# Casts of expert weights spread over four stages, rows cleared four to a run between the value loads, and two sets of gathered weights

## The edit

- The casts of the ten PRE experts (30, one matrix each) were all issued in stage A; now 21 are issued in A, five in G and four in B.
- The stores that clear XB were 78 of one block of 128 rows, all before the value loads of stage B in SyncE's queue; now they are 20 of up to four blocks, of which six stand before the value loads, six between them and eight behind.
- w_in is laid out by the host in the order in which it is loaded, one contiguous run to a partition and column group. The constants are loaded in order of need, some of them at tile 5 and some in stage M, and the first waits name only what they need.
- The gathered weights have two sets of buffers in place of one; a block's three gathers are issued together, two blocks ahead. The output buffers of the overflow block go from three to two.

```diff
+WIN_COLS = ((1536, 1568), (256, 512), (512, 1024), (2080, 2592), (2592, 3104), (0, 256), (1024, 1536), (1568, 2080))
...
-    w_in = din("w_in", [D, INW])
+    w_in = din("w_in", [128, 8 * INW])
...
+    CAST_A = (5, 7, 8, 9, 10, 11, 12, 13, 14, 15, 16, 17, 18, 19, 20, 21, 22, 23, 25, 27, 29)
+    CAST_G = (1, 4, 7, 10, 13)
+    CAST_B = (5, 15, 25, 35)
+    CAST_C = ()
...
-        OVW = W0 - 2 * 6144
-        assert OVW >= ROUT
+        OVW = W0 - 3 * 6144
+        assert W0 - 2 * 6144 >= ROUT and OVW >= ME2 + NTO * (XW // 2)
+        wgo, wuo, wdo = [], [], []
         AR.off = OVW
-        wgo = sb("wgo", [128, 8, 512], BF16)
-        wuo = sb("wuo", [128, 8, 512], BF16)
-        wdo = sb("wdo", [128, 4, D], BF16)
+        for i in range(2):
+            wgo.append(sb("wgo%d" % i, [128, 8, 512], BF16))
+            wuo.append(sb("wuo%d" % i, [128, 8, 512], BF16))
+            wdo.append(sb("wdo%d" % i, [128, 4, D], BF16))
...
-        yso = [sb("yso%d" % i, [128, D]) for i in range(NYB)]
+        yso = [sb("yso%d" % i, [128, D]) for i in range(2)]
...
         def sp_const(e):
-            for i in range(3):
-                sp_x(e, i)
+            sp_x(e, 0)
+            e.dma_start(out=n1bc, in_=vecs[0:1, :].partition_broadcast(128)).then_inc(c_n1, 16)
+            sp_x(e, 1)
             e.dma_start(out=cm, in_=cmat).then_inc(c_sp, 16)
+            e.dma_start(out=wz, in_=wz_d).then_inc(c_sp, 16)
             e.dma_start(out=vc, in_=vcol).then_inc(c_sp, 16)
             e.dma_start(out=cst, in_=cs_t).then_inc(c_sp, 16)
-            e.dma_start(out=wz, in_=wz_d).then_inc(c_sp, 16)
-            e.dma_start(out=n1bc, in_=vecs[0:1, :].partition_broadcast(128)).then_inc(c_sp, 16)
-            e.dma_start(out=n2bc, in_=vecs[1:2, :].partition_broadcast(128)).then_inc(c_sp, 16)
-            e.dma_start(out=fnbc, in_=vecs[2:3, :].partition_broadcast(128)).then_inc(c_sp, 16)
-            e.dma_start(out=gnbc, in_=vecs[3:4, 0:512].partition_broadcast(128)).then_inc(c_sp, 16)
-            e.dma_start(out=rbbc, in_=rb_d[0:1, :].partition_broadcast(128)).then_inc(c_sp, 16)
-            e.dma_start(out=wr, in_=wr_d.rearrange("(c p) n -> p c n", p=128)).then_inc(c_sp, 16)
-            e.dma_start(out=rvec, in_=rvec_d).then_inc(c_sp, 16)
-        C_SP = 176
+            sp_x(e, 2)
+        C_SP = 64
+
+        def sp_const_late(e):
+            e.dma_start(out=n2bc, in_=vecs[1:2, :].partition_broadcast(128)).then_inc(c_late, 16)
+            e.dma_start(out=gnbc, in_=vecs[3:4, 0:512].partition_broadcast(128)).then_inc(c_late, 16)
+            e.dma_start(out=rbbc, in_=rb_d[0:1, :].partition_broadcast(128)).then_inc(c_late, 16)
+            e.dma_start(out=wr, in_=wr_d.rearrange("(c p) n -> p c n", p=128)).then_inc(c_late, 16)
+            e.dma_start(out=rvec, in_=rvec_d).then_inc(c_late, 16)
+        C_LATE = 80
 
         def pool_const(e):
+            def columns(k, done):
+                c0, c1 = WIN_COLS[k]
+                o = 8 * sum(b - a for a, b in WIN_COLS[:k])
+                e.dma_start(out=wtile[c0].rearrange("p c n -> p (c n)"), in_=w_in[:, o:o + 8 * (c1 - c0)]).then_inc(done, 16)
+
             e.dma_start(out=identb, in_=cmat[:, 0, :]).then_inc(c_pool, 16)
-            e.dma_start(out=band, in_=band2.rearrange("k p n -> p k n")).then_inc(c_pool, 16)
-            e.dma_start(out=trib, in_=tri_d).then_inc(c_pool, 16)
-
-            w_v = w_in.rearrange("(c p) n -> p c n", p=128)
-            for c0, c1 in ((1536, 1568), (256, 512), (512, 1024)):
-                e.dma_start(out=win[:, :, c0:c1], in_=w_v[:, :, c0:c1]).then_inc(c_win, 16)
-            for c0, c1 in ((2080, 2592), (2592, 3104)):
-                e.dma_start(out=win[:, :, c0:c1], in_=w_v[:, :, c0:c1]).then_inc(c_win2[0], 16)
-            for c0, c1 in ((0, 256), (1024, 1536), (1568, 2080)):
-                e.dma_start(out=win[:, :, c0:c1], in_=w_v[:, :, c0:c1]).then_inc(c_win2[1], 16)
-
-            e.memset(zxf, 0.0).then_inc(c_zx, 1)
-            e.wait_ge(c_zx, 1)
-            e.memset(zxf[:, 512:513], 4.0 * OWN).then_inc(c_zx, 1)
+            for k in range(3):
+                columns(k, c_win)
+            for k in range(3, 5):
+                columns(k, c_win2[0])
+            for k in range(5, 8):
+                columns(k, c_win2[1])
+            e.dma_start(out=band, in_=band2.rearrange("k p n -> p k n")).then_inc(c_band, 16)
...
-            e.wait_ge(c_sp, C_SP)
-            e.wait_ge(c_pool, 48)
-            e.wait_ge(c_dve, 1)
+            e.wait_ge(c_pool, 16)
...
+            e.wait_ge(c_n1, 16)
             xnorm(0)
             xnorm(1)
+            e.wait_ge(c_sp, C_SP)
+            for h in range(4):
+                ins = e.tensor_copy(out=maskFB[:, h, :], in_=cm[:, 1 + h // 2, :])
+            ins.then_inc(c_dve, 1)
...
-        def cast(e, m0, m1):
-
-            for m in range(m0, m1):
-                k, t = m // 3, m % 3
-                if t < 2:
-                    e.dma_start(out=(WGS, WUS)[t][k], in_=(ewg, ewu)[t][PRE[k]].rearrange("(p c) n -> p (c n)", c=8)).then_inc(c_pre, 16)
-                else:
-                    e.dma_start(out=WDS[k], in_=ewd[PRE[k]]).then_inc(c_pre, 16)
+        NCA, NCG, NCB = len(CAST_A), len(CAST_A) + len(CAST_G), len(CAST_A) + len(CAST_G) + len(CAST_B)
+
+        def cast(e, m, done):
+            k, t = m // 3, m % 3
+            if t < 2:
+                e.dma_start(out=(WGS, WUS)[t][k], in_=(ewg, ewu)[t][PRE[k]].rearrange("(p c) n -> p (c n)", c=8)).then_inc(done, 16)
+            else:
+                e.dma_start(out=WDS[k], in_=ewd[PRE[k]]).then_inc(done, 16)
...
-                if 4 <= n < NTW:
-                    cast(e, 3 * len(PRE) * (n - 4) // (NTW - 4), 3 * len(PRE) * (n - 3) // (NTW - 4))
+                if n in CAST_A:
+                    cast(e, CAST_A.index(n), c_pre)
...
+                if n == 5:
+                    sp_const_late(e)
...
+                if k in CAST_G:
+                    cast(e, NCA + CAST_G.index(k), c_pre)
...
+        NZ = (NROW + 511) // 512
+
+        def empty_rows(e, k0, k1):
+            for k in range(k0, k1):
+                n = min(4, (NROW - 512 * k) // 128)
+                e.dma_start(out=XB[512 * k:512 * k + 128 * n, :].rearrange("(p a) c -> p (a c)", a=n),
+                            in_=zx[:, 0:n * (XW // 2)]).then_inc(c_zero, 16)
+
         def sp_B(e):
 
 
             e.wait_ge(c_zx, 2)
-            for blk in range(NROW // 128):
-                e.dma_start(out=XB[blk * 128:(blk + 1) * 128, :], in_=zx).then_inc(c_zero, 16)
+            empty_rows(e, 0, 6)
             for u in range(16, 24):
                 _, r4, s0 = units[u]
                 if u == 16:
                     e.wait_ge(p_U, N1)
                 if u == 20:
+                    empty_rows(e, 6, 12)
                     e.wait_ge(p_U, N1 + 24)
                 for k in range(2):
                     r = 4 * (s0 + k) + r4
                     j = 4 * (u - 16) + 2 * k
                     e.dma_start(out=vall[:, j:j + 2, :], in_=VS.rearrange("(n d) c -> d n c", d=16)[r, :, :].rearrange("(k p) c -> p k c", p=128)).then_inc(ld_v[2 + (u - 16) // 4], 16)
-            e.wait_ge(c_zero, 16 * (NROW // 128))
+            empty_rows(e, 12, NZ)
+            e.wait_ge(c_zero, 16 * NZ)
...
+            e.memset(zxf, 0.0).then_inc(c_zx, 1)
+            e.wait_ge(c_zx, 1)
+            e.memset(zxf[:, :, 512:513], 4.0 * OWN).then_inc(c_zx, 1)
             for idx in range(2 * NIT):
                 if by_pool(idx):
+                    if idx // 4 in CAST_B:
+                        cast(e, NCG + CAST_B.index(idx // 4), c_pre)
...
+            e.wait_ge(d_wrow, 2)
+            e.wait_ge(a_rt, 2)
+            e.memset(wgo[0], 0.0).then_inc(d_ov, 1)
+            e.memset(wuo[0], 0.0).then_inc(d_ov, 1)
+            e.memset(wdo[0], 0.0).then_inc(d_ov, 1)
...
-            e.memset(wgo, 0.0).then_inc(pl_ov, 1)
-            e.memset(wuo, 0.0).then_inc(pl_ov, 1)
-            e.memset(wdo, 0.0).then_inc(pl_ov, 1)
+            e.memset(wgo[1], 0.0).then_inc(pl_ov, 1)
+            e.memset(wuo[1], 0.0).then_inc(pl_ov, 1)
+            e.memset(wdo[1], 0.0).then_inc(pl_ov, 1)
...
-            def gather_gu(b):
+            def gather_w(b):
 
                 off = bass.IndirectOffsetOnAxis(ap=wrow[:, b:b + 1], axis=0)
-                e.indirect_dma_start(out=wgo.rearrange("p c n -> p (c n)"), out_offset=None, in_=wg_rows, in_offset=off,
-                                     bounds_check=bw, oob_is_err=False).then_inc(ld_og, 16)
-                e.indirect_dma_start(out=wuo.rearrange("p c n -> p (c n)"), out_offset=None, in_=wu_rows, in_offset=off,
-                                     bounds_check=bw, oob_is_err=False).then_inc(ld_og, 16)
-
-            def gather_d(b):
-                e.indirect_dma_start(out=wdo.rearrange("p c n -> p (c n)"), out_offset=None, in_=wd_rows,
-                                     in_offset=bass.IndirectOffsetOnAxis(ap=wrow[:, b:b + 1], axis=0),
```

(91 more changed lines are left out.)

30 lines of the change are left out of this document (11 added, 19 removed).

## The program it belongs to

```python
def reference(x, ...):
    h = x
    for l in range(DEPTH):                       # DEPTH = 1
        u = _rmsnorm(h, norm1_w[l])
        proj = u @ w_in[l]                       # 1024 -> 3104
        gq, gk, gv, gg, glf, glb, aq, ak, av = jnp.split(proj, split_at, axis=-1)
        gla_out = _gla_mixer(gq, gk, gv, gg, glf, glb, ...)   # gated linear attention, both directions
        att_out = _dilated_mixer(aq, ak, av)                  # 3 banded patterns, dilation 1, 4, 16
        h = h + jnp.concatenate([gla_out, att_out], axis=-1) @ w_out[l]
        u = _rmsnorm(h, norm2_w[l])
        # top-1 of 4 groups, top-2 of its 8 experts; 32 experts of 1024 -> 512 -> 1024
        moe = _hier_moe(u.reshape(B * S, D), ...)
        h = h + moe.reshape(B, S, D)
    return _rmsnorm(h, final_norm_w)

# in _hier_moe, for a block of rows of one expert:
(jax.nn.silu(xblk @ w_gate[eid]) * (xblk @ w_up[eid])) @ w_down[eid]
```

## Where the time went without the edit

| | |
|---|---|
| Time, median of 3 runs | 1739.62 us (1734.86 to 1743.62) |
| The profiled execution's own time | 1755.37 us |
| Its span (slowest core, core 4) | 1753.7 us |
| Spans of the 8 cores | 1714.8 to 1753.7 us |
| PE busy | 1149.3 us, 66% |
| VectorE, ScalarE, GpSimd busy | 815.8, 642.9, 631.5 us |
| Software DMA queue | 166.28 MB, 50.1% of 16 engines |
| Hardware DMA queue | 139.02 MB, 28.0% of 16 engines |
| HBM read, written | 533.48 MB, 133.39 MB |

### Profiler output for the unedited kernel

How to read it: one execution, slowest core, us unless ns; L and a number is a source line. 1 busy time by engine, 2 the same in 40 slices (tenths; PEclk the granted TensorE clock), 3 DMA queues, 4 the chain that set the end, 5 groups by cost and what they waited for, 6 DMA issues and landing times.

```text
span 1753.7 us, 32264 instructions; the slowest of 8 cores (1714.8 to 1753.7 us)
## 1 busy us (share of the span) xinstructions
PE 1149.3 (66%) x9987; PEld 741.3 (42%) x10108; DVE 815.8 (47%) x1766; ACT 642.9 (37%) x1539; POOL 631.5 (36%) x713
## 2 busy tenths in 40 slices
PE   1778996997658564835971178678678679678600
PEld 1345553554335442614650155445445446345400
DVE  1335775674356365961435033333334235234357
ACT  1455674665359894851430011111111111111123
POOL 2224554562235232311325544344344335344100
PEclk9898999999855797967975599888889889889855
DMA  9796888689764998059653467978998989899688
GB/s 198 132 145 151 155 160 147 141 163 155 117 197 141 223 191 186 25 104 208 170 166 134 160 117 187 200 169 190 202 189 185 210 165 214 215 162 216 244 253 322
DMA packets 130658, 307.38 MB, mean 175 GB/s; under 512 B 37717, under 2 KB 78805, under 8 KB 115196
## 3 DMA queue, kind: packets, MB, share of 16 engines
q0 software_dynamic: 54592, 166.28, 50.1%
q1 hardware_dynamic: 75900, 139.02, 28.0%
HBM read 533.48 MB, written 133.39 MB: 380 GB/s over the span
## 4 chain that ended last, share of the span: by engine, by line
PE 37%; DMA 32%; issue 8%; SPq 7%; ACT 5%; DVE 5%; POOL 3%; POOLq 1%; ACTq 0%; DVEq 0%
DMA arena<-ewu,arena 17%; PE p_pf L454 8%; PE p_pf L1725 8%; SPq L1111 6%; DMA KS<-arena 5%; PE p_pf L1713 5%; DMA H<-arena 4%; DMA out<-arena 3%; DMA arena<-w_in 3%; PE p_pf L474 3%; PE p_pf L1737 2%; PE p_pf L1765 1%; PE p_pf L492 1%; POOLq L326 1%; PE p_pb L1309 1%
## 5 line engine op out<-in xcount | busy, mean ns | idle before, releaser
L454 PE MATMUL p_pf<-arena 128*128 128x512 bf16 x976 | 230.3, 384 | 15.5 <-DMA arena<-w_in 11.0
L1725 PE MATMUL p_pf<-arena 128*128 128x512 bf16 x450 | 135.3, 467 | 134.9 <-DMA arena<-ewu,arena 131.3
L1713 PE MATMUL p_pf<-arena 128*128 128x192 bf16 x2048 | 175.2, 247 | 0.0
L1713 PEld LDWEIGHTS p_pf<-arena 128*128 128x128 bf16 x2048 | 170.6, 98 | 7.8 <-issue 0.4
L454 PEld LDWEIGHTS p_pf<-arena 128*128 128x128 bf16 x1024 | 97.5, 99 | 117.6 <-issue 16.6
L1725 PEld LDWEIGHTS p_pf<-arena 128*128 128x128 bf16 x480 | 54.0, 116 | 208.3 <-issue 179.4
L1190 ACT ACTIVATE arena<-p_pf,arena 128x512 bf16<-128x512 f32 x192 | 123.2, 729 | 36.1 <-PE p_pf L1139 35.3
L1889 DVE TENSOR_TENSOR arena<-arena,p_pf 128x512 bf16<-128x512 f32 x30 | 20.6, 687 | 247.7 <-PE p_pf L1725 247.7
L1802 ACT ACTIVATE arena<-p_pf 128x192 f32<-128x192 f32 x128 | 40.6, 330 | 213.6 <-PE p_pf L1713 201.2
L1166 PE MATMUL p_pb<-arena 128*64 128x128 bf16 (+1 forms) x1280 | 66.5, 244 | 61.2 <-DVE arena L1210 21.1
L1210 POOL TENSOR_TENSOR arena<-arena 128x512 bf16<-128x512 bf16 x48 | 56.3, 1172 | 122.0 <-ACT arena L1190 122.0
(11 more groups left out here) (261 smaller groups left out, 2649.1 us busy)
## 6 DMA issues: line engine op xcount, KB each, us to landing
arena<-xw SPq DMA_DIRECT2D x48, 512.0 KB, 5.7
arena<-ewg POOLq DMA_DIRECT2D x22, 1024.0 KB
arena<-ewu POOLq DMA_DIRECT2D x22, 1024.0 KB
arena<-ewd POOLq DMA_DIRECT2D x22, 1024.0 KB
XB<-arena SPq DMA_DIRECT2D x78, 258.0 KB, 12.1
arena<-YT SPq DMA_DIRECT2D x16, 1024.0 KB, 11.7
WGS<-ewg POOLq DMA_DIRECT2D x10, 1024.0 KB, 12.0
WUS<-ewu POOLq DMA_DIRECT2D x10, 1024.0 KB, 11.2
```

Source lines behind the costliest of these rows:

```text
L454: ins = e.matmul(t[:, 0:c1 - c0], lhsT=xnT[i % 2][:, c, :], rhs=win[:, c, c0:c1], start=(c == 0), stop=(c == 7))
L1713: ins = e.matmul(pf[u % 3][:, t * 256:t * 256 + CAP], lhsT=w[:, c, fc * 128:(fc + 1) * 128], rhs=xT[ex % 2][:, c, :], start=(c == 0), stop ...
L1725: ins = e.matmul(pf[u % 3][:, :], lhsT=xTo[:, c, :], rhs=w[:, c, :], start=(c == 0), stop=(c == 7))
```

## Expected

PE's waits for DMA at the start, in the dilated attention and in the experts were taken as the bound; 20 + 18 + 7 + 40 = 85 us off 1739.6 gave 1655 us, with 1620 to 1692 us for 8 in 10.

## Measured

The kernel now needs 4.9% less time.

The changed kernel took 1661.59 us (median of 4 runs, 1647.79 to 1699.79) where the kernel before took 1741.62 us beside it: ratio 0.9514, 95% interval 0.943 to 0.9599. Measured again later it took 1651.16 us against 1752.71 us: ratio 0.942, interval 0.9374 to 0.9465.

A forecast was written before the change was run, and what follows sets the result against it.

The forecast's parts named there:

- Expert stage: Expert stage: a second set of gathered weights, gathers issued an expert earlier, recovers the drained queue; 40 us saved.
- upper bound of 60 us: Expert stage: about 6 us recoverable in each period of three experts, ten periods, 60 us at most.
- Casts out of the projection stage: Nine casts move into the two stages after the projection stage, whose stores wait less for them; net 7 us saved.
- The start: Kernel start: fewer constants awaited and w_in in long contiguous rows bring the first matmul from 52.6 to near 32 us; 20 us saved.
- The clearing of rows: Dilated attention: six long clearing stores instead of 78 before the value loads remove nearly all of PE's 20.2 us wait; 18 us saved.
- The slower case: Expert stage: waiting for two overflow output buffers costs some 3 us an expert over 30, giving 1750 us; slower given 0.03.

## Looking back

### Why the prediction was right, and where its terms were off

Forecast was 1655 us, 85 us under the kernel before, by four terms: 20 us at the start, 18 in the dilated attention, 7 through the nine casts that left the projection stage, 40 in the expert stage. The measured time is 1661.59 us, 80 us under the 1741.62 us of the kernel before, and in a later measurement 1651.16 us against 1752.71 us, 102 us less. The direction and the reading of the expert stage were right; the casts' term was not, and that the sum still came within 7 us of the time is in part luck (last paragraph).

**The main cause** has two parts. Two sets of gathered weights take the expert stage from 669.9 to 620.4 us (medians over the cores); with one set put back alone it took 676.0 us and the kernel 1706.1 us. And the new schedule of the casts (copies of expert matrices to bf16 in device memory) takes off some 37 us by stages: with all casts put back into the projection stage, by the old schedule, the gated linear attention began at 493.1 us in place of 429.2, while that attention fell from 103.4 to 83.0 us and the dilated attention from 182.8 to 175.5; 64 - 20 - 7 = 37 us. The ratios to the kernel before, 0.959 with all casts put back and 0.942 or 0.9514 without, make it 13 to 30 us.

- **Expert stage, forecast 40 us, measured 50.** The reading was that PE's 131 us of waits for gathers (the slowest core's) were waits for the expert load ahead of them in the one software queue, that the bytes bound what can be had, and that the drained queue, 6 us in 65, is what comes back. The runs bear it out. On core 0 the period of three experts is 57.8 us after (products of the same kind start at 1111.91, 1169.60, 1227.44 and 1285.33 us), 7 us shorter than the 65 us of the slowest core before, and the DMA share of 323 us near the stage's end rose from 0.88 to 0.96. Without any gathers the stage took 611.3 us, 9 less, with the share at 1.00 in its middle, although PE had still been waiting 44 to 80 us for gathers. So waits of 107 to 131 us by core were worth 50, as most of that time would only have been spent waiting for the next transfer. The size was off: of its upper bound of 60 us the forecast took off 20 for the overflow block's output buffers, cut from three to two. In the changed kernel VectorE has no such wait. It shows, with 106.3 us on one core, in the kernel without gathers, where no gather of rows stops PE first. The third buffer was never put back, so what it is worth is open.
- **Casts out of the projection stage, forecast a net 7 us, measured 37 by stages.** This step failed. The 7 us stood for nine casts fewer in front of the stores of the keys, less what they cost later, with no row behind its size and none on where in the stage those stores wait. They wait at certain tiles. A cast takes some 12 us to land, the tiles in the middle last 14 us and those at both ends 10 us; where a tile gets more casts than it has time for, a store of keys takes 16 to 30 us to land and VectorE, then PE, stand still. With all casts put back this happens four times (25.33, 29.55, 18.98 and 21.20 us on one core). With the same 21 casts as in the changed kernel, but twelve of them in the short tiles, one to each, the stage took 443.6 us instead of 402.7. In the stages behind it five casts cost 20 us and four cost 7 us, 27 us in all, where the forecast's whole net was 7.
- **The start, forecast 20 us, measured 15 at the first product.** It comes at 24.8 us in place of 39.8. The 52.6 us that the prediction called the first product was that of the second group, which waited 11.0 us more; on the same core, core 4, it moved by 14 us, to 38.4. There PE's wait for the first normalised row fell from 32.6 to 10.1 us, but the first columns of w_in then held PE for 12.7 us where they had held it for 1.6, and the next for 5.9 us where it had been 11.0. That wait for w_in is what the forecast's 20 us had too little of. Whether these 15 us are worth anything hangs on the casts: with all of them in the projection stage that stage ends within 2 us of where it ended before.
- **The clearing of rows, forecast 18 us, measured 14 on the median core.** With no cast in it, the dilated attention took 175.5 us in place of 189.5. The 20.2 us wait for the values stood on the even cores alone (14.4 to 20.7 us), and those gained 16 to 23 us. The odd ones waited at most 1.9 us for them and still gained 8 to 12 us. In the first 90 us of the stage on core 3 the DMA share was 1.07 or more before, and 0.53, 0.18 and 0.67 in three windows without the clearing stores ahead; which waits of PE that shortened isn't shown, nor were the clearing stores put back alone. Four casts then took 7 us of the 14 back, so that 7 are seen.
- **The slower case**, an output buffer wait of 3 us an expert in place of the gathers', did not come about: the changed kernel has no such wait. Its sum was wrong too. 30 times 3 us is 90 us, less 45 us gained is 45 us more than before, which is 1785 us and not 1750.

The stages gained 15 + 50 + 50 + 7 - 20 = 102 us (15 at the first product, 50 more by the start of the gated linear attention), and the median core's span 97, where 85 were forecast. Counted from the kernel with all casts put back, the 102 are 37 for the casts, 14 for the clearing, 50 for the experts and 1 for the start. The forecast's terms for the casts and the experts were 30 and 10 us too small, those for the start and the clearing 19 and 4 us too large. The time gained 80 and 102 us in the two measurements, since a time is its slowest core's: in the profile of the first the two cores that took longest over the projection stage had run it at a granted clock of 0.81, some 40 us longer than the others. That loss, which no term named, brought the time of the first measurement nearer to the forecast.

### What to carry to other kernels

A wait for a small transfer in a shared queue can be a wait for what stands ahead of it. Removing it here gave back about the time in which the DMA engines had had nothing to do, which windows of 6 us showed and the total of waits didn't. Background transfers are best placed by the length of the stretch in which each must fit, here one of 12 us to a tile of 14 us, and the stall to look for is a late landing of a small store in the loop. A wait read on one core is looked up on the others before it is counted in full.

### What the hardware showed that was not expected

**Granted clock by core.** Windows of 105 to 420 us in the changed kernel's first profile, on core 0 and core 3 (us, busy us of the engines, granted clock, DMA share, GB/s):

```profile
core 0 of [0, 1, 2, 3, 4, 5, 6, 7], span 1665.6 us
...
105.00:420.00 315.00, 308.54 (x2177) 175.58 (x2212) 173.44 (x429) 191.62 (x483) 152.86 (x202) 0.81 0.62 139
...
core 3 of [0, 1, 2, 3, 4, 5, 6, 7], span 1640.2 us
...
105.00:420.00 315.00, 298.72 (x2434) 173.79 (x2431) 202.90 (x470) 206.95 (x535) 158.21 (x217) 1.00 0.69 147
```

PE is busy 309 of 315 us on core 0 and 299 on core 3, but at a granted clock of 0.81 against 1.00, between the chip's two levels of 1.2 and 2.4 GHz and at the higher one; the 512-column product took 437 ns in the median against 379 ns. Core 1 stood at 0.81 too, the other six at 0.99 or 1.00. Stage A took 442.2 and 440.7 us on cores 0 and 1 and 400.4 to 404.7 on the others: 40 us, as much as the casts' gain, and in this execution those two cores have the longest spans. Before the change, with PE idle in between (266 to 278 us busy of the same 315), all eight stood at 0.93 to 0.97. The Trainium skill (TensorE: Matmul & The Clock Gate, Seeing it yourself) names a current limiter that takes a die to 13/16 of the clock, that is 0.8125. The size agrees with the 0.81 here; that it takes "the whole die" does not agree in this stretch, for cores 2 and 3 of the same die ran at 0.99 and 1.00. In the execution of 1699.79 us all four cores of the other die had a low clock, 0.78 to 0.80 as the mean of the whole run; it has no trace. Why the low clock struck in the one execution and not in the second profile of the same kernel is open.

**A store on one queue held up by casts on another.** In the kernel before, the store of the keys on SyncE's hardware queue lands after 4.1 us in the median and 24.9 us at most (core 2). With all casts put back into stage A these are 7.8 and 29.5 us, in the changed kernel 3.1 and 10.7 us. The Trainium skill (DMA: Bandwidth & Descriptors, Issuing engines are not separate DMA queues) says that transfers run on the same 16 DMA engines whichever engine starts them. The landing of 29.55 us, behind two casts and with a third issued 7.6 us into it, agrees with it. From 262 to 296 us of that kernel, on core 3, the software queue, with the casts, has 128 packets that took 71.2% of the 16 engines' time and the hardware queue 1221 packets that took 12.9%. That makes about 3.0 us for a packet of a cast and 0.06 us for one of a store, an estimate from these shares. A store whose short packets each wait for a long one would land late even though the engines are not full; no run shows this alone.
